# A 64-column sample operand, spread sample tiles cleared beforehand, and the sample unit second in its group

### What does this kernel compute?

```python
h = rmsnorm(x, norm1_w)                       # (tokens, 1024)
proj = h @ w_in                               # columns for three head groups
# mLSTM: C_t = f C_{t-1} + i k v^T            4 heads of 64
# gated delta rule: S_t = a (I - b k k^T) S_{t-1} + b k v^T   4 heads of 128
# HGRN2: S_t = diag(f) S_{t-1} + (1-f) i^T    4 heads of 64
x = x + concat(head_norm(...) * gates) @ w_out
gate, up = split(rmsnorm(x, norm2_w) @ w_gate_up)
x = x + (silu(gate) * up) @ w_down
# outputs: y for prompt and sample, and every layer's new states for both
```

### What does the change do?

Four things are joined. The sample unit of a token-major group multiplies a 64-column operand, high parts in columns 0 to 31 and low parts in 32 to 63, with the high and then the low slab; rows 0 to 31 and 32 to 63 of the bank are added afterwards. In each group the sample unit stands second and no longer last. The spread tiles of the sample chunk lie 68 columns apart in memory that GpSimd clears at the end of the recurrence, so that the products with the decays are written straight into their own columns, by GpSimd for keys and queries of the delta rule and by VectorE for the other two. The decay of the delta states is done head by head, three heads ahead of the delta targets and one where all four stood. The prompt states of two head groups move to the end of memory, and the mask of columns goes.

The core of the diff:

```diff
+    ORDER = (0, NT - 1, *range(1, NT - 1))
+    END = NT - 1
+    units, flat_units = [], [(n, p) for n in range(len(FLAT)) for p in range(NT)]
     while flat_units:
         at = len(units)
         units.append(("norm", at // 4 - 1) if at in (4, 8, 12, 16) else ("flat", flat_units.pop(0)))
     norm_sq = [m.view(bufs_at + i * SEQ, SEQ) for i in range(2)]
+    low_part = m.view(bufs_at + 2 * SEQ, GROUP)
...
+        both_parts = tensor([KT, 2 * SAMP], F32R)
...
-                n, i = what
+                n, p = what
+                i = ORDER[p]
                 w2 = FLAT[n][2] // 2
                 n_tok, tokens = tile_rows(i), slice(i * P, i * P + tile_rows(i))
                 for k in range(KT):
-                    if i == 0:
+                    if p == 0:
                         slabs.wait(pe, k, NF + n)
                     for half in range(2):
                         cols = slice(half * w2, (half + 1) * w2)
-                        mm = three_passes(pe, m.bank[2 * (u % 4) + half][0:n_tok, 0:w2],
-                                          h.highs[:, k, tokens], h.lows[:, k, tokens],
-                                          slabs.highs[:, k, cols], slabs.lows[:, k, cols],
-                                          k == 0, k == KT - 1)
+                        if i == NT - 1:
+
+                            out, both = m.bank[2 * (u % 4) + half][0:2 * n_tok, 0:w2], both_parts[:, k]
+                            if n == 0 and k == 0 and half == 0:
+                                pe.wait_ge(sig["sample_parts"], 2)
+                            pe.matmul(out, both, slabs.highs[:, k, cols], start=k == 0, stop=False)
+                            mm = pe.matmul(out, both, slabs.lows[:, k, cols], start=False, stop=k == KT - 1)
+                        else:
+                            mm = three_passes(pe, m.bank[2 * (u % 4) + half][0:n_tok, 0:w2],
+                                              h.highs[:, k, tokens], h.lows[:, k, tokens],
+                                              slabs.highs[:, k, cols], slabs.lows[:, k, cols],
+                                              k == 0, k == KT - 1)
                         if k == KT - 1:
                             mm.then_inc(sig["bank_done"], 1)
-                        elif i == NT - 1 and half == 1:
+                        elif p == END and half == 1:
...
+            def sample_unit(u, place, w2):
+
+                ours = (u % 4) // 2 == mine
+                if not ours and mine == 0:
+                    return
...
+                for half in range(2) if ours else ():
+                    bank = m.bank[2 * (u % 4) + half]
+                    to = m.tokp[0:SAMP, NT - 1, place, half * w2:(half + 1) * w2]
+                    eng.wait_ge(sig["bank_done"], 2 * u + half + 1)
+                    if mine == 0:
+                        copy(to, bank[0:SAMP, 0:w2])
+                        copy(low_part[0:SAMP, half * w2:(half + 1) * w2], bank[SAMP:2 * SAMP, 0:w2]).then_inc(read, 1)
+                    else:
+                        sums = sig["sample_lows"]
+                        copy(to, bank[SAMP:2 * SAMP, 0:w2]).then_inc(sums, 1)
+                        lows_taken[0] += 1
+                        eng.wait_ge(sums, lows_taken[0])
+                        eng.tensor_tensor(to, to, bank[0:SAMP, 0:w2], ALU.add).then_inc(read, 1)
+                if not ours:
+                    to = m.tokp[0:SAMP, NT - 1, place, 0:2 * w2]
+                    eng.wait_ge(sig["first_banks_read"], banks_read(False, u))
+                    eng.tensor_tensor(to, to, low_part[0:SAMP, 0:2 * w2], ALU.add).then_inc(sig["sample_added"], 1)
+
             def unit(u, i, place, w2):
+                if i == NT - 1:
+                    sample_unit(u, place, w2)
+                    return
...
-                elif i == 1 and n > 0:
-
-                    act.wait_ge(sig["first_banks_read"], banks_read(False, n - 1))
-                    act.wait_ge(sig["last_banks_read"], banks_read(True, n - 1))
+                elif p == 1 and n > 0:
+
+                    act.wait_ge(sig["first_banks_read"], banks_read(False, last_unit(n - 1)))
+                    act.wait_ge(sig["last_banks_read"], banks_read(True, last_unit(n - 1)))
                     if n == 1:
+                        act.wait_ge(sig["sample_added"], 1)
...
+            act.copy(both_parts[:, :, 0:SAMP], h.highs[:, :, SEQ:]).then_inc(sig["sample_parts"], 1)
+            act.wait_ge(sig["h_split"], KT)
+            act.copy(both_parts[:, :, SAMP:], h.lows[:, :, SEQ:]).then_inc(sig["sample_parts"], 1)
...
+def spread_tiles(m):
+
+    n = 2 * SAMP + NSEQ * (2 * SAMP + DSEQ) - SAMP
+    at = m.tokp_at
+    tiles = []
+    for x in (H, 2, 2):
+        tiles.append(m.view(at, x, n))
+        at += x * n
+    assert at <= m.tokp_at + (CHUNKS - 1) * 3 * GROUP
+    return tiles
...
+    def own_columns(ap, z):
+
+        n = 2 * T + L
+        return ap[:, :, z * T:z * T + nseq * n].rearrange("p x (b n) -> p x b n", n=n)[:, :, :, 0:L]
+
+    def for_seq(ap, i, b):
+
+        return ap[:, i, b * 2 * T:(b + 1) * 2 * T]
...
-            mul(kd, kn, edb).then_inc(sig["gd_kd"], 1)
-            if sample:
-                pool.wait_ge(sig["gd_qn"], 1)
-            mul(qd, qn, edb).then_inc(sig["gd_qd"], 1)
-            if sample:
-                pool.wait_ge(sig["gd_kd"], 1)
-                pool.wait_ge(sig["gd_qd"], 1)
-                for h in range(H):
-                    mul(kqx[:, h, :, 0], bc(kd[:, h].unsqueeze(1), P, nseq, T), seqcol)
-                    x = mul(kqx[:, h, :, 1], bc(qd[:, h].unsqueeze(1), P, nseq, T), seqcol)
-                x.then_inc(sig["gd_x"], 1)
-                for x in (mks, hkdT):
-                    pool.memset(x, 0.0).then_inc(sig["keys_cleared"], 1)
-                pool.wait_ge(sig["gd_x"], 1)
+            mul(own_columns(kqx, 0), seqs(kn), seqs(edb)).then_inc(sig["gd_x"], 1)
+            pool.wait_ge(sig["gd_qn"], 1)
+            mul(own_columns(kqx, 1), seqs(qn), seqs(edb)).then_inc(sig["gd_x"], 1)
+            for x in (mks, hkdT):
+                pool.memset(x, 0.0).then_inc(sig["keys_cleared"], 1)
...
-            if sample:
-                pool.wait_ge(sig["ml_W"], 1)
-                pool.wait_ge(sig["hg_qe"], 2)
-                pool.wait_ge(sig["ml_qw"], 2)
-                for ready, out, src in (("mqx_ready", mqx, mqw), ("hqx_ready", hqx, hqe)):
-                    for h in range(H):
-                        x = mul(out[:, h // 2, :, h % 2], bc(src[:, h].unsqueeze(1), P, nseq, T), seqcol)
-                    x.then_inc(sig[ready], 1)
...
-                    mul(hqe[half, odd::2, :], hq[half, odd::2, :], bH[half]).then_inc(sig["hg_qe"], 1)
+                    mul(own_columns(hqx, odd)[half], seqs(hq)[half, odd::2], seqs(bH)[half]).then_inc(sig["hg_qe"], 1)
...
-                    mul(mqw[half, odd::2, :], mq[half, odd::2, :], wexp[half, odd::2, :]).then_inc(sig["ml_qw"], 1)
+                    mul(own_columns(mqx, odd)[half], seqs(mq)[half, odd::2], seqs(wexp)[half, odd::2]
+                        ).then_inc(sig["ml_qw"], 1)
...
+            def gd_decay(h):
+
+                dve.wait_ge(sig["gd_kS"], h + 1)
+                e = seqs(edb)[:, h, :, L - 1]
+                mul(S[:, h], S[:, h], bc(e.unsqueeze(2), P, nseq, DKG)).then_inc(sig["gd_decayed"], 1)
...
+                for h in range(H - 1):
+                    gd_decay(h)
                 delta_targets()
...
-            dve.wait_ge(sig["gd_kS"], 1)
-            for h in range(H):
-                e = seqs(edb)[:, h, :, L - 1]
-                mul(S[:, h], S[:, h], bc(e.unsqueeze(2), P, nseq, DKG)).then_inc(sig["gd_decayed"], 1)
+            gd_decay(H - 1)
...
-                        mm = pe.matmul(out, kqx[:, h, b].rearrange("p z t -> p (z t)"), st["S_gd"][:, h, b],
+                        mm = pe.matmul(out, for_seq(kqx, h, b), st["S_gd"][:, h, b],
                                        start=False, stop=(b == nseq - 1))
-                mm.then_inc(sig["gd_kS"], 1)
+                    mm.then_inc(sig["gd_kS"], 1)
...
+            for name in ("h", "gd_gated", "hg_gated", "hg_delta"):
+                pool.wait_ge(*done(name, CHUNKS - 2))
+            for x in spread_tiles(m):
+                pool.memset(x, 0.0)
...
```

More of the change, by code:

```diff
@@ L55 @@
 LI, LF, GG, BETA = 0, 4, 8, 12
-ARENA = 21240
+ARENA = 21756
 SLOTS = 11
@@ L88, in constants @@
     put("end_s", (same & (t % DSEQ == DSEQ - 1))[:, :k])
-    b, tt = np.meshgrid(np.arange(NSEQ), np.arange(k), indexing="ij")
-    put("seq_of_column", np.broadcast_to((tt // DSEQ == b).reshape(1, -1), (P, NSEQ * k)))
     put("seq_of_row", (np.arange(P)[:, None] // DSEQ) == np.arange(NSEQ)[None])
@@ L172, in __init__ @@
         self.S_gd = self.take(H, 1, DKG)
-        self.C_ml = self.take(2, 2, DKM + 1)
-        self.S_hg = self.take(2, 2, DKH)
         self.m_ml = self.take(H, 1)
@@ L189, in open_area @@
             self.area = t
+            at = self.words - 4 * (DKM + 1 + DKH)
```

(59 more changed lines are left out.)

### Where does the old version spend its time?

How to read it: one execution, slowest core, us unless ns; L and a number is a source line. 1 busy time by engine, 2 the same in 40 slices (tenths; PEclk the granted TensorE clock), 3 DMA queues, 4 the chain that set the end, 5 groups by cost and what they waited for, 6 DMA issues and landing times. The chain is left out here.

```text
span 1878.4 us, 35801 instructions
## 1 busy us (share of the span) xinstructions
PE 1728.2 (92%) x13452; PEld 1658.4 (88%) x13452; DVE 969.6 (52%) x2140; ACT 834.8 (44%) x1861; POOL 99.4 (5%) x171
## 2 busy tenths in 40 slices
PE   5999978887899999999979999789779999999998
PEld 4999968776799999999979998688659999999997
DVE  5365356766653334454453932676665544445353
ACT  5234644666343333334342455466553433333343
POOL 0020110003000000000000110100120000000000
PEclk8999999997899999999989999999889999999998
DMA  4321100004475332322043210000136733233211
GB/s 158 110 85 41 46 4 1 1 1 77 140 100 132 89 86 87 106 79 79 0 142 92 81 57 1 5 1 1 48 70 151 116 98 89 84 89 110 74 46 48
DMA packets 128709, 132.83 MB, mean 71 GB/s; under 512 B 32630, under 2 KB 95522, under 8 KB 128584
## 3 DMA queue, kind: packets, MB, share of 16 engines
q1 hardware_dynamic: 128584, 131.22, 26.4%
HBM read 121.53 MB, written 9.66 MB: 70 GB/s over the span
## 5 line engine op out<-in xcount | busy, mean ns | idle before, releaser
L332 PE MATMUL bank<-arena 128*128 128x272 f32 (+4 forms) x3488 | 1011.3, 290 | 20.9 <-DVE arena L376 14.9
L334 PE MATMUL bank<-arena 128*128 128x272 f32 (+4 forms) x3488 | 1008.5, 289 | 0.0
L333 PE MATMUL bank<-arena 128*128 128x272 f32 (+4 forms) x3488 | 1004.0, 288 | 0.0
L332 PEld LDWEIGHTS bank<-arena 128*128 128x128 f32 (+1 forms) x3488 | 652.4, 187 | 26.3 <-DVE arena L376 14.6
L333 PEld LDWEIGHTS bank<-arena 128*128 128x128 f32 (+1 forms) x3488 | 653.6, 187 | 3.0 <-issue 2.1
L334 PEld LDWEIGHTS bank<-arena 128*128 128x128 f32 (+1 forms) x3488 | 653.3, 187 | 0.9
L376 DVE TENSOR_TENSOR arena<-sbuf,arena 128x512 fp32r<-128x512 f32 x296 | 201.1, 689 | 303.3 <-ACT arena L372 303.3
L372 ACT CAST arena<-sbuf 128x512 fp32r<-128x512 f32 x296 | 180.3, 618 | 328.9 <-PE bank L334 318.5
L3062 DVE TENSOR_TENSOR arena<-sbuf,arena 128x544 fp32r<-128x544 f32 x88 | 63.8, 725 | 132.7 <-ACT arena L2986 132.7
L2986 ACT CAST arena<-sbuf 128x544 fp32r<-128x544 f32 x88 | 56.9, 647 | 156.1 <-PE bank L334 151.1
L372 ACT CAST arena<-arena 128x512 fp32r<-128x512 f32 (+1 forms) x128 | 77.7, 622 | 108.5 <-PE bank L334 100.0
(11 more groups left out here) (388 smaller groups left out, 1805.7 us busy)
## 6 DMA issues: line engine op xcount, KB each, us to landing
sbuf<-in_w_gate_up SPq DMA_DIRECT2D x176, 256.0 KB, 3.1
arena<-in_w_in SPq DMA_DIRECT2D x96, 256.0 KB, 2.9
sbuf<-in_w_down SPq DMA_DIRECT2D x88, 256.0 KB, 2.7
arena<-in_w_in SPq DMA_DIRECT2D x32, 260.0 KB, 2.6
sbuf<-in_w_out SPq DMA_DIRECT2D x32, 256.0 KB, 4.1
sbuf<-in_state_gdn_S SPq DMA_DIRECT2D x8, 512.0 KB, 6.4
out_s_S<-sbuf SPq DMA_DIRECT2D x8, 512.0 KB
arena<-in_x_prompt SPq DMA_DIRECT2D x4, 512.0 KB, 7.3
```

The costliest lines, as they stand in the source:

```text
L332: pe.matmul(out, wH, hH, start=first, stop=False)
L333: pe.matmul(out, wH, hL, start=False, stop=False)
L334: return pe.matmul(out, wL, hH, start=False, stop=last)
```

### How long did it take before?

| | |
|---|---|
| median of 3 runs | 1882.0 us (1879.62 to 1887.36) |
| the profiled execution | 1880.19 us, span 1878.4 us, granted clock 0.966 |
| TensorE matmul busy | 1728.2 us, 92% of the span |
| VectorE busy | 969.6 us, 52% |
| ScalarE busy | 834.8 us, 44% |
| GpSimd busy | 99.4 us, 5% |

### What did the forecast say?

TensorE was taken to set the pace in the input phase's token-major groups, and VectorE's chain in the sample chunk. 1882 - 11.3 (matmuls) - 7.4 (two layers of 3.7 in the sample chunk) = 1863 us, range 1855 to 1873.

### What happened to the run time?

Change in run time: -0.83%.

The kernel after takes 1867.65 us (median of 4 runs, 1867.21 to 1868.13) against 1881.78 us before (1879.62 to 1887.36): a ratio of 0.9917, with a 95% interval of 0.9901 to 0.9933. That is 14.1 us, where 18.7 had been forecast. Run once more it took 1866.46 us (5 runs, 1863.66 to 1868.07), beside 1882.75 us for the kernel before measured along with it: 16.3 us less, a ratio of 0.9915 with an interval of 0.9901 to 0.9929.

What follows compares the result with a forecast made beforehand.

Steps and rivals of the forecast that it cites:

- Matmuls saved: Input phase, six sample units: 32 matmuls in place of 48 at 0.118 us each, 11.3 us off the path.
- The new place: Token-major groups of the input phase: moving the sample unit within its group was by itself counted as nothing.
- VectorE's six products: Sample chunk: six small products fall from 3.79 to about 1.3 us, 2.4 us off the path to the delta products.
- The decays under the products: Sample chunk: three of four state decays run under the delta products; next step 1.7 us earlier, 1.3 kept.
- GpSimd's second stretch of products: Sample chunk: this GpSimd work is off the path, so its removal is worth nothing.
- The clearing of the tiles: GpSimd clears 4,608 columns a layer, an estimated 4.1 us beside the last chunk, counted as hidden.
- The strongest way to slower: Sample-row waits hold VectorE's queue and, with the clearing, stop TensorE over 18.7 us: some 1892 us; slower 0.04.

### Why was the prediction right, and where it was not?

**The outcome and its cause.** The forecast was 1863 us, faster, in a range of 1855 to 1873; the kernel takes 1867.65 us, 14.1 less than before (1866.46 in a second timing). The main cause is the joined operand, 32 matmuls in a sample unit in place of 48: with three passes of 32 columns put back alone, the kernel took 1877.6 us, 10.0 more than the first timing and 11.2 more than the second. The second cause is that GpSimd no longer reads beside VectorE's six small products in the sample chunk: with eight idle products put back on GpSimd alone it took 1871.5 us, 3.9 to 5.1 more.

**Matmuls saved: right.** The forecast took 16 matmuls off each of six units at 0.118 us, 11.3 us. In the trace after they are gone (13356 matmuls, 13452 before), the pace with 64 stationary columns is 0.119 us, and putting them back costs 10.0 to 11.2 us.

**The new place, counted as nothing: wrong, and the sum came out by luck.** The forecast counted the move of the sample unit from the last to the second place of its group as nothing. By itself it brings nothing: with 48 matmuls in the sample unit and that unit second, the stretch from the first norm unit to the recurrence took 78.5 and 78.2 us in the two layers, before 78.6 and 78.2. But with 32 matmuls the place matters: with the short unit put last again the kernel took 1872.1 us, 4.5 to 5.7 more. Two waits show why. The last unit of the first group hides the split of the next group's weights, and a unit of 3.8 us ends before ScalarE, busy with the norms, comes to them: TensorE then waited 2.2 us for VectorE's split of the first slab, where it waits 0.2 us with a full unit last. At the end of the phase it waited 2.7 us in place of 1.6, since VectorE's two copies and two additions for the joined operand come behind the last matmul (1.75 us, where two copies take 0.78). So VectorE had room for the additional work, as the forecast said, in the new place only. The forecast took the whole 11.3 us for the operand alone, and by these waits and that time 5 to 6 of it hang on the place. The change moved the unit as well, so the sum did not suffer.

**VectorE's six products: right.** The forecast read from the trace before that six small products took 0.63 us each beside GpSimd and five like them 0.22 without, and put 2.4 us a layer on it. They went from 3.79 to 1.35 us, the stretch up to the delta products from 31.2 to 26.4 us in two layers, and with GpSimd kept busy to 4.07 and 31.7 us. The Trainium skill, "SBUF — State Buffer", section "Who interferes with whom", says that a VectorE instruction with two SBUF inputs contends with a GpSimd instruction that reads SBUF, and not with one that only writes it. The traces agree with both halves. The first half is the 4.07 us, where the same products take 1.35 without GpSimd's reads. For the second, here are two products of VectorE with two SBUF inputs, before and then after, where GpSimd's clearing of 4.01 us runs beside them:

```profile
405.83 0.76 DVE L2512 TENSOR_TENSOR arena<-sbuf,arena 128x256 f32<-128x256 f32 x2
```

```profile
402.47 0.76 DVE L2567 TENSOR_TENSOR arena<-sbuf,arena 128x256 f32<-128x256 f32 x2
```

**The decays under the products: wrong, the term of the sum that failed.** The forecast kept 1.3 us a layer, 2.6 in all, for three decays moved in front; 0.3 a layer came of it. VectorE's next step did come earlier, 454.17 us against the delta products' last head at 448.70, where before it was 461.20 against 453.77: 2.0 us. But TensorE has its own list behind the delta products, from the mLSTM output to the delta output, and it comes to the first additions to the states 10.31 us after that head in both kernels. What VectorE's earlier step shortens is the wait of the second group of additions, 0.16 us after and 0.45 before. The forecast followed VectorE's queue to its end and did not ask when TensorE would come for the result. With the decays put back behind the products alone, the wait was 0.45 us again and the kernel took 1866.9 us: no difference that the times can show.

**GpSimd's second stretch of products, counted as nothing: right.** Before, GpSimd made eight more products beside the delta products. With the decays put back and these eight still gone, TensorE came to the first additions 10.31 us after the last head and to the second 1.54 us later, as before (10.31 and 1.55).

**The clearing of the tiles, counted as hidden: right.** It takes 4.0 us on GpSimd beside the last chunk; four layers with the clearing had recurrences of 172.1 to 172.2 us, as long as before.

**The rest.** 11.3, 4.8 and 0.6 make 16.7 us; 14.1 were measured in the first timing and 16.3 in the second, so the gap is 0.4 to 2.6 us, hardly more than the timings differ. In the profiles it goes with stretches where TensorE's granted clock is below 1.00. In the kernel after, the input phase of layer 0 up to the first norm unit took 154.7 us, and 151.6 in a second profile of the same kernel. Half of these 3.1 us were lost in the first 20 us of the phase, where the granted clock was 0.69 in the one and 0.76 in the other. The other half lies behind a wait: TensorE stands for 2.09 us in both profiles, until ScalarE has emptied a bank. In the first profile the matmuls behind that wait came 0.22 to 0.23 us apart for 3.5 us (granted clock 0.52), and then 0.13:

```profile
133.57 0.53 PE L331 MATMUL bank<-arena 128*128 128x272 f32 x1 [2.09 <-ACT sbuf L613]
133.90 0.43 PE L332 MATMUL bank<-arena 128*128 128x272 f32 x1
134.12 0.43 PE L333 MATMUL bank<-arena 128*128 128x272 f32 x1
...
137.18 0.29 PE L332 MATMUL bank<-arena 128*128 128x272 f32 x1
137.31 0.29 PE L333 MATMUL bank<-arena 128*128 128x272 f32 x1
```

In the second they came 0.13 us apart at once, behind the same wait (granted clock 1.00):

```profile
132.19 0.37 PE L331 MATMUL bank<-arena 128*128 128x272 f32 x1 [2.09 <-ACT sbuf L613]
132.39 0.29 PE L332 MATMUL bank<-arena 128*128 128x272 f32 x1
132.52 0.29 PE L333 MATMUL bank<-arena 128*128 128x272 f32 x1
```

The wider steps are the lower of the clock's two levels, 1.2 GHz, and the others the upper, 2.4 GHz. The recurrences took 346.1 us, and 347.2 the second time, against 344.3 before. This is read from profiles; no run held the clock fixed, so that the share is argued and not shown, and why the clock fell more often in one profile than in another is open. The Trainium skill, "TensorE: Matmul & The Clock Gate", section "What's actually happening", says that the monitor behind the clock runs free of the kernel's start, and that the same kernel can lose more or less in different runs; the 154.7 and 151.6 us of one kernel agree with that.

The strongest way to slower, VectorE's queue held by the waits for the sample rows and the clearing in front of the last chunk, did not come: the trace after shows no wait of TensorE at the sample units, and the clearing held no recurrence up.

### What carries over to other kernels?

Before an engine's wait is counted as won, follow the result to the instruction that uses it, and see when that engine's own list gets there: 2.0 us earlier on VectorE were worth 0.3 us, because TensorE came no earlier. When a piece of work is made shorter, ask what it was hiding where it stands, and where its new side work falls: here the shorter unit kept its gain only in a place where no split of weights leaned on it and its additions did not come last. Small VectorE instructions with two inputs in SBUF are best kept clear of long GpSimd reads: their own length is not what they cost there.

### What did the runs show of the hardware?

Beside GpSimd's products of 128 x 256, which read SBUF, a small VectorE product with two SBUF inputs takes about as long as one of GpSimd's, 0.63 to 0.68 us on average against 0.69, though its own work is 0.22 us. Each of the six ends 0.08 to 0.09 us after one of GpSimd's products ends. A VectorE instruction with only one of its two inputs in SBUF, the other in a bank, took 0.28 us beside the same GpSimd products and 0.28 without them. Beside a GpSimd memset of 4.0 us two VectorE products of 128 x 256 with two SBUF inputs took 0.76 us, as without it.

The number of stationary columns, 32 or 64, does not change the pace of matmuls with 260 moving columns: 0.118 and 0.119 us.

The recurrence took 172.1 to 173.8 us in the fourteen layers of the seven profiles, with the clearing and without: 172.1 to 172.2 in the six with a mean granted clock of 0.96 or 0.97, and 173.4 to 173.8 in the seven at 0.93 or 0.94.
